# A sparse mixture-of-experts stage: surplus row blocks unrolled beside the first block, or one pipelined body per expert in nested block loops

**Trace summary.** The page is one execution under the profiler, slowest core; times in us unless marked ns, Lnnn a source line. Parts: engine busy times, 40 slices in busy tenths (PEclk is TensorE's granted clock), DMA queues, the critical chain, the costliest instruction groups (busy, mean ns, idle before and its releaser), DMA issues.

```text
span 1300.3 us, 22619 instructions
## 1 busy us (share of the span) xinstructions
PE 1151.0 (89%) x8992; PEld 804.4 (62%) x8993; DVE 484.0 (37%) x1089; ACT 245.7 (19%) x564; POOL 236.7 (18%) x160
## 2 busy tenths in 40 slices
PE   7999989998999999999998999777888667788776
PEld 5646489998448878888868885533444333444432
DVE  2203155567662614342564312422332212333224
ACT  1302023332001211064111101211111101111112
POOL 0460056888770000000102000300000000000000
PEclk9899999999999999999998999989999878999888
DMA  9337737653437454432443095699999999599996
GB/s 341 130 129 299 284 131 291 244 208 129 143 133 238 130 194 171 152 130 83 112 130 130 1 369 217 227 373 401 429 430 428 428 427 428 242 429 429 429 428 252
DMA packets 88169, 334.86 MB, mean 258 GB/s; under 512 B 24353, under 2 KB 25505, under 8 KB 72882
## 3 DMA queue, kind: packets, MB, share of 16 engines
q1 hardware_dynamic: 71488, 331.83, 65.2%
q10 hardware_dynamic: 16626, 2.24, 1.1%
HBM read 332.22 MB, written 1.84 MB: 257 GB/s over the span
## 4 chain that ended last, share of the span: by engine, by line
PE 73%; DMA 16%; DVE 5%; issue 4%; ACT 1%; POOL 0%; SPq 0%; DVEq 0%
PE ps L539 18%; PE ps L1207 10%; PE ps L708 8%; DMA main<-in_w_up 8%; DMA main<-in_w_gate 5%; PE ps L777 5%; PE ps L549 4%; PE ps L594 4%; PE ps L1224 3%; PE ps L1093 2%; DMA main<-in_l_ffn_w_up 2%; PE ps L1187 2%; PE ps L1160 1%; PE ps L970 1%; DMA main<-in_l_gla_w_out 1%
## 5 line engine op out<-in xcount | busy, mean ns | idle before, releaser
L1207 PE MATMUL ps<-main 128*32 128x256 f32 x2176 | 182.2, 423 | 77.9 <-issue 39.5
L539 PE MATMUL ps<-main 128*128 128x256 f32 x1088 | 239.4, 382 | 0.0
L539 PEld LDWEIGHTS ps<-main 128*128 128x128 f32 x1088 | 207.5, 191 | 32.7 <-issue 4.6
L1207 PEld LDWEIGHTS ps<-main 128*32 128x32 f32 x2176 | 93.2, 121 | 165.0 <-issue 114.6
L708 PE MATMUL ps<-main 128*128 128x128 f32 x1232 | 140.5, 276 | 4.5 <-DMA main<-in_l_ffn_w_up 2.0
L708 PEld LDWEIGHTS ps<-main 128*128 128x128 f32 x1232 | 138.5, 192 | 6.5 <-issue 3.5
L2190 DVE TENSOR_TENSOR main<-main,ps 64x256 f32<-64x256 f32 x34 | 14.4, 423 | 203.0 <-ACT main L1590 127.6
L777 PE MATMUL ps<-main 128*128 128x512 f32 x154 | 68.2, 605 | 3.6 <-DVE main L1773 3.6
L1224 PE MATMUL ps<-main 128*32 128x256 f32 x1088 | 65.8, 381 | 4.9 <-ACT main L1596 3.5
L1902 DVE SCALAR_TENSOR_TENSOR main<-ps,cols,main 128x255 f32<-128x255 f32 (+2 forms) x72 | 33.0, 480 | 69.7 <-ACT main L1451 68.0
L549 PE MATMUL ps<-main 128*128 128x512 f32 x128 | 55.6, 594 | 0.7 <-DVE main L1985 0.6
(11 more groups left out here) (386 smaller groups left out, 1421.9 us busy)
## 6 DMA issues: line engine op xcount, KB each, us to landing
main<-in_w_up SPq DMA_DIRECT2D x32, 2048.0 KB, 23.6
main<-in_w_gate SPq DMA_DIRECT2D x32, 2048.0 KB, 19.1
main<-in_w_down SPq DMA_DIRECT2D x32, 2048.0 KB, 26.5
main<-in_w_in SPq DMA_DIRECT2D x15, 2048.0 KB, 7.9
main<-in_w_ada SPq DMA_DIRECT2D x12, 2048.0 KB, 9.9
main<-in_l_ffn_w_up SPq DMA_DIRECT2D x22, 1024.0 KB, 4.8
main<-in_l_gla_w_in SPq DMA_DIRECT2D x6, 2048.0 KB, 17.6
main<-in_l_ffn_w_down SPq DMA_DIRECT2D x11, 1024.0 KB, 5.1
```

What stands on the lines that cost most here:

```text
L539: m = pe.matmul(ps[:, banks[m4 // 2], (m4 % 2) * T:(m4 % 2) * T + T], chunk8(n)[:, k, m4 * P:(m4 + 1) * P], act[:, k, :], start=(k == 0), ...
L1207: m = pe.matmul(ps[q * SLOTS:(q + 1) * SLOTS, 5, 0:T], rows[:, k, :], w, start=(k == 0), stop=(k == KD - 1))
```

**Timings so far.**

| | us |
|---|---|
| median of 3 runs | 1297.34 |
| lowest, highest | 1293.72, 1301.68 |
| profiled execution | 1302.08 |
| its span | 1300.3 |
| TensorE busy | 1151.0 |
| VectorE busy | 484.0 |
| ScalarE busy | 245.7 |
| queue q1 (loads), share of 16 DMA engines | 65.2% |

**Reference program.**

```python
def hier_moe(h, w_route_grp, w_route_exp, w_gate, w_up, w_down):
    p_grp = softmax(xt @ w_route_grp)            # 4 groups, best one taken
    top_gp, g_idx = lax.top_k(p_grp, 1)
    in_grp = ...                                 # logits of the group's 8 experts
    top_pe, e_local = lax.top_k(softmax(in_grp), 2)
    gates = top_pe / sum(top_pe) * top_gp
    ...                                          # rows sorted by expert
    hb = silu(xb @ w_gate[e]) * (xb @ w_up[e])   # 1024 -> 512
    yb = hb @ w_down[e]                          # 512 -> 1024
    ...                                          # out[token] += gate * yb

x = layer_norm(alpha * x + (1.0 + gt2) * hier_moe(x * (1.0 + sc2) + sh2, ...), ln_g[1], ln_b[1])
```

**Change tried.** One block body per expert on each engine. The body stands in three nested loops over blocks: `a` in 0..1, `c` in a..2a, `b` in c..c (for c below 2) or c..7 (for c = 2), each with a test `count > . * SLOTS`; so block 0 is one pass, block 1 a second, later ones the third level. Counts are clamped to at least 1. In each body the next block (of this expert or the first of the next) is gathered between gate/up and the hidden rows. The slot is freed by the count of blocks done: SyncE reads the counts itself, adds the number of blocks, and waits on `gate_up_done` and `down2_done`; `gate_up_free`, `expert_done`, `placed` and the drain are gone. Outputs stay in quarters: one VectorE product `y_quarters` over 128 x 256, and each block is placed in the following block's body by eight products that contract 32 rows of one quarter each, from four groups of partitions into banks 0 to 3; bank q now holds quarter q of both token halves. The weighted selection is written four times side by side, so that its turn has a copy in every group. Warm-up products go from 12 to 4, the gate row is broadcast by quarters, Silu's table is loaded ahead, the final norm and the stores are regrouped.

```diff
-            keep_warm(12, 3)
+            keep_warm(4, 3)
...
-            for k in range(KD):
-                m = pe.matmul(ps[:, 6 + k // 4, (k % 4) * P:(k % 4 + 1) * P], mod[:, 40 + k:41 + k].broadcast_to([P, P]), ident, start=True, stop=True)
+            for t in range(2):
+                for q in range(4):
+                    n = 40 + 2 * q + t
+                    m = pe.matmul(ps[q * SLOTS:(q + 1) * SLOTS, 7, T + t * P:T + (t + 1) * P], mod[:, n:n + 1].broadcast_to([P, SLOTS]), ident, start=True, stop=True)
...
+            def load_expert(e, s):
+                count = sp.value_load(count_i[0:1, bass.ds(e - NSLOT, 1)], min_val=1, max_val=T)
+                sp.reg_add(done, done, (count + SLOTS - 1) >> 5)
+                blocks = sp.snap(done)
+                sp.wait_ge(S["gate_up_done"], blocks * 2)
                 load_matrix(e, s, 0)
                 load_matrix(e, s, 1)
+                sp.wait_ge(S["down2_done"], blocks)
                 load_matrix(e, s, 2)
...
+            def place(n, last=False):
+                pe.wait_ge(S["y_scaled"], n + 1)
+                pe.wait_ge(S["selgT_ready"], n + 1)
                 for j in range(NT):
+                    for q in range(4):
+                        rows = slice(q * SLOTS, (q + 1) * SLOTS)
+                        m = pe.matmul(ps[:, q, j * T:(j + 1) * T], selgT[rows, j * P:(j + 1) * P], y_quarters[rows, :],
+                                      start=False, stop=last, skip_group_check=True)
...
+            def pe_block(s, uses, parted):
                 n = pe.snap(blocks)
                 pe.wait_ge(S[f"gate_up{s}_loaded"], uses * (16 if s == PARTED else 32))
                 if not parted:
                     up_loaded(s, uses)
+                pe.wait_ge(S["xs_ready"], n + 1)
+                gate_up(s, (0, 1) if parted else (0, 1, 2, 3))
+                gather(n + 1)
+                if parted:
+                    up_loaded(s, uses)
+                    gate_up(s, (2, 3))
+                turn_hidden(n)
+                place(n)
+                turn_selection(n)
+                turn_gathered(n + 1)
+                pe.wait_ge(S[f"downs{s}_loaded"], uses * 16)
+                down(s, n)
+
+            def pe_expert(e, s, uses, parted=False):
+                count = pe.value_load(count_i[0:1, bass.ds(e, 1)], min_val=1, max_val=T)
+                with pe.Fori(0, 2) as a:
+                    with pe.If(count > a * SLOTS):
+                        with pe.Fori(a, 2 * a + 1) as c:
+                            with pe.If(count > c * SLOTS):
+                                with pe.Fori(c, c + 1 + (c >> 1) * (T // SLOTS - 3)) as b:
+                                    with pe.If(count > b * SLOTS):
+                                        pe_block(s, uses, parted)
...
+            place(pe.snap(blocks), last=True)
```

ScalarE and VectorE, in the same nest, but as one body in one loop over all 32 experts:

```diff
+            def act_block():
                 n = act.snap(blocks)
                 act.wait_ge(S["gate_up_done"], n * 2 + 1)
                 act.activation(gact, ps[0:2 * SLOTS, 5, 0:T], ACT.Silu).then_inc(S["gate_act"], 1)
+                copy_gathered(n + 1)
                 act.wait_ge(S["h_turned"], n + 1)
                 act.activation(hidT, ps[:, 5, T:2 * T].rearrange("p (t c) -> p t c", t=2)[:, :, 0:2 * SLOTS], ACT.Copy).then_inc(S["hT_ready"], 1)
+                copy_selection(n)
                 act.reg_add(blocks, blocks, 1)
...
+            def dve_block(e, b, count):
                 n = dve.snap(blocks)
+                more = (count - (b + 1) * SLOTS + T - 1) >> 8
+                select((e + 1 - more).with_bounds(min_val=0, max_val=NE), ((b + 1) * SLOTS * more).with_bounds(min_val=0, max_val=T - SLOTS))
                 dve.wait_ge(S["gate_act"], n + 1)
                 dve.wait_ge(S["gate_up_done"], n * 2 + 2)
                 dve.tensor_tensor(hrows[0:2 * SLOTS, :], gact, ps[2 * SLOTS:P, 5, 0:T], ALU.mult).then_inc(S["h_ready"], 1)
+                select_weighted(e, b * SLOTS, n)
+                take_gathered(n + 1)
                 dve.wait_ge(S["down2_done"], n + 1)
+                dve.tensor_tensor(y_quarters, ps[:, 7, 0:T], gt_quarters, ALU.mult).then_inc(S["y_scaled"], 1)
                 dve.reg_add(blocks, blocks, 1)
...
+            act.activation(rooted, eps, ACT.Silu)
...
+            act.wait_ge(S["experts_summed"], 1)
+            for h in range(2):
+                if h == 1:
+                    act.wait_ge(S["last_half_read"], 1)
+                act.activation(by_quarter(sums[:, h * HALF:(h + 1) * HALF], 2), summed(1, 2 * h, 2), ACT.Identity, accum_out=lsum[:, h:h + 1]).then_inc(S["sums_copied"], 1)
...
+            dve.wait_ge(S["experts_summed"], 1)
+            for h in (1, 0):
+                if h == 0:
+                    dve.wait_ge(S["sums_copied"], 1)
+                for q in range(2 * h, 2 * h + 2):
+                    m = dve.bn_stats(out=last_parts[:, q, :], in_=ps[:, q, 0:T])
...
+            centre(0, summed(0, 0, 4))
             finish(0)
+            centre(1, by_quarter(sums, 4))
             finish(1)
```

More of the change, by code:

```diff
@@ L1146, in _, with gather, turn_gathered @@
             pe.wait_ge(S["tables_ready"], 2)
[L1148 to L1157, removed]
+            blocks = pe.alloc_register("pe_blocks")
+            pe.reg_mov(blocks, 0)
+            def gather(n):
+                pe.wait_ge(S["sel_ready"], n + 1)
                 for j in range(NT):
                     for q in range(4):
-                        m = pe.matmul(ps[q * SLOTS:(q + 1) * SLOTS, 4, 0:T], sel[s][:, j, :], x[:, j, q * T:(q + 1) * T], start=(j == 0), stop=(j == 1))
-                        if frees is not None and j == 0 and q == 0:
-                            m.then_inc(frees, 1)
+                        m = pe.matmul(ps[q * SLOTS:(q + 1) * SLOTS, 4, 0:T], sel[:, j, :], x[:, j, q * T:(q + 1) * T], start=(j == 0), stop=(j == 1))
                 m.then_inc(S["xs_done"], 1)
-                pe.reg_add(gathers, gathers, 1)
-            def turn_gathered():
-                pe.wait_ge(S["xrows_ready"], pe.snap(gathers))
+            def turn_gathered(n):
+                pe.wait_ge(S["xrows_ready"], n + 1)
                 for t in range(2):
@@ L1285, in _ @@
                 for g in range(NSLOT):
-                    pe_expert(i * NSLOT + PEELED + g, (PEELED + g) % NSLOT, i + (1 if g == 0 else 2), g == 0, g == NSLOT - 1)
-            turn_selection(selg3, pe.snap(blocks) + 2)
-            pe.wait_ge(S["yexp_ready"], pe.snap(blocks) * 4 + 3)
-            pe.wait_ge(S["selgT_ready"], pe.snap(places) + 1)
-            for j in range(NT):
-                for half in range(2):
-                    pe.matmul(ps[:, 2 * j + half, :], selgT[:, j * P:(j + 1) * P], y3[:, half * HALF:(half + 1) * HALF],
-                              start=False, stop=True, skip_group_check=True).then_inc(S["experts_summed"], 1)
+                    pe_expert(i * NSLOT + PEELED + g, (PEELED + g) % NSLOT, i + (1 if g == 0 else 2), g == NSLOT - 1)
+            place(pe.snap(blocks), last=True)
         @block.scalar
@@ L2142, in _, with rank_slots @@
             dve.wait_ge(S["tables_ready"], 2)
-            blocks, gathers, turns = (dve.alloc_register(n) for n in ("dve_blocks", "dve_gathers", "dve_turns"))
-            for r in (blocks, gathers, turns):
-                dve.reg_mov(r, 0)
-            def rank_slots(e, b):
-                slots = consts[:, bass.ds(CONSTS["slot"][0] + b * SLOTS, SLOTS)]
+            blocks = dve.alloc_register("dve_blocks")
+            dve.reg_mov(blocks, 0)
+            def rank_slots(e, first):
+                slots = consts[:, bass.ds(CONSTS["slot"][0] + first, SLOTS)]
```

321 lines of the change are left out of this document (113 added, 208 removed).

**Effect.** New time over old: 0.9833, so faster.

The changed kernel takes 1275.23 us in the median of four runs (1273.42 to 1277.72), the old one 1298.17 beside it (1293.72 to 1301.68): a ratio of 0.9833 [0.9811, 0.9855], faster by 22.9 us where 17.8 were forecast. The profiled executions are 1274.91 and 1302.08 us, 27.2 apart. Of that, 6.4 us lie in code that did not change: the last projection before routing issues its weights at 742.33 us instead of 748.72.

The account below looks back on a forecast made before the run. The prediction took the weight stream to bound the kernel; start -2.0, early hole -3.0, late hole -13.0 and tail +0.2 gave -17.8 us, from 1297.34 to 1279.5, range 1273 to 1291 (own bounds 1274 to 1286).

Parts of the forecast that it names:

- The bound: Expert stage: the weight stream at 428 GB/s sets the pace, 14.7 us per expert, more than TensorE's 8.8 to 12.3.
- late hole: Stream dry 13.5 us around 1106 to 1120, from unpipelined surplus blocks of two large experts; 13.0 saved, 8.5 to 13.5.
- early hole: Stream loses 6.1 us between 846 and 902 from first-pass TensorE stalls at jumps over never-run bodies; 3.0 saved.
- chain of dates: Forecast times of both large experts' blocks, with the loads waiting for their slots issued at 1077 and 1099 us.
- Start: Start of the weight stream: fewer warm-ups (1.7 us) and first load after gate/up alone (0.3), 2.0 earlier, 0 to 2.5.
- Place: Placing a block's output by eight products in four row groups and four banks takes 1.1 us.
- the other end (3.6): Upper bound for the new place: 3.6 us, as the old place took for the same 2048 columns one after another.
- rival 1: Places run one after another (3.6 us), first-pass stalls stay; blocks 13.8 us, about -6 us, 1291; chance 0.13.
- Length of a block: TensorE's time for a new block: 8.8 + 1.1 + 0.4 + 1 = 11.3 us, between 10.3 and 14.8.
- Tail: After the last expert: place ends 2.7 us earlier, statistics and norm later (+2.9); together +0.2, between -1 and +6.
- Rival 2: Only the late hole closes, start or tail give back more than thought: -10 us, 1287; chance 0.15.
- Rival 3: Jumps cost TensorE a fresh instruction fetch every block: 15.3 us a block, 65 us later, 1362; chance 0.10.

Follow-up runs that it names:

- experiment 1: Old kernel with counts cut at 32, so no surplus block runs though its code stays: 1283.88 us against 1295.95, ratio 0.9913.
- Experiments 1 and 2: Old kernel with counts cut at 32, 1283.88 us; then also with the never-run surplus bodies removed from TensorE, ScalarE and VectorE, 1274.81 us, ratio 0.9843.
- experiment 4: Old kernel with four warm-up products in place of twelve, nothing else: 1307.09 us, ratio 1.0073.
- experiment 7: Changed kernel with a never-run body of 208 TensorE instructions (52 products) ahead of each expert's nest: 1299.63 us, ratio 1.0026.
- experiment 8: Changed kernel with idle products after every down projection: twelve (2.89 us) 1332.37 us, thirty-two 1483.21 us in one execution, four (1.10 us) 1282.93 us.
- experiment 6: Changed kernel with a never-run body of 264 TensorE instructions (66 products) ahead of each expert's nest: 1488.83 us, ratio 1.15.
- experiment 5: Old kernel with four warm-up products, the other eight put back behind the second routing product: 1295.88 us, ratio 0.999.

**Why the prediction was right, point by point.**

- **The bound and the late hole** were right. 13.0 us were taken; the trace shows 13.5 gone and experiment 1 gives 12.1 for it, with an early hole 2.6 larger. The chain of dates came out early: the loads were forecast for 1077 and 1099 and went out at 1060.17 and 1080.37. In the changed kernel A starts at 1045.23 instead of 1060.15, 14.9 us sooner (6.4 of chance, 1.6 of the start and 6.1 of the early hole make 14.1 of it), and from there A+3's issue comes 14.9 us later against the 17 forecast.
- **The early hole** is the mis-sized term. "If the stalls go (+6.1), if they stay (-3): I take 3.0." The stalls went, the hole with them: 6.1. Experiments 1 and 2 show that the bodies which are jumped over, the prediction's cause, make the hole, and price them at 9.1 us there; that it is the jump that stalls, as the prediction has it, is not shown (experiment 4 moves the stalls with the same jumps, experiment 7 has them in the midst of gate/up). Halving between two cases gave a number that neither would have given.
- **Start:** 2.0 forecast, 1.6 seen. The first gate/up came 1.2 us earlier net of chance, after a wait of 0.88 us for VectorE that was 0.32 before. Experiment 4 shows the 1.7 us of the eight calls, and that in the old kernel the same edit cost 11 us by what it did to the code behind, which the term's range (0 to 2.5) didn't hold. That the changed kernel had no such stall is luck as far as the prediction goes.
- **Place:** 1.1 taken, 1.15 measured, the other end (3.6) is out, and rival 1 with it. The length agrees with what the Trainium skill (TensorEngine Tiling (Array Packing), Restrictions and Gotchas) says of row tiles in different banks. Whether they would have run one after another in one bank wasn't tried. The other half of that sentence of the prediction, that a change of tiling mode drains the engine, stands on the same page of the Trainium skill under Key Properties. No idle time is listed at these changes (turn of the hidden rows 1051.63 to 1052.07, place from 1052.00), so no drain is to be seen here.
- **Length of a block:** 11.3 forecast, 12.7 measured over a turn, inside the bounds 10.3 to 14.8. Rival 1's block, priced at 13.8 and under the stream's 14.7, would by the measured turn have been 15.2 and over it. Unparted blocks are 9.4 and 10.9. Two parts were left out: the parted block of 16.4, which works its halves in a row and its gate half at a granted clock of 0.66 (so for most of it at the lower of the two levels, 1.2 GHz, after 2.18 us of issue; the up half at 1.00), and that the nest's tests come to TensorE only at a change of expert, 2.15 us for the 1.3 to 1.8 before. It cost nothing, as 12.7 still lies under 14.7, but it is why another 2.9 us cost 57 in experiment 8.
- **Tail:** place earlier, statistics later, both nearly to the tenth. Down starts 2.56 us after the end of the up half (1256.34 to 1258.90), for 1.42 before: +1.14 (forecast +1.15). From down's end to place 0.65 for 1.79: -1.14 (-1.25). From the last place to the last finish 7.95 us, forecast 8.4, before 5.1. The stores take 0.6 less. Net about -0.3 for +0.2.
- **Rival 2** (only the late hole closes) fell with the early hole. **Rival 3** did not happen in the kernel, but fetches in steady turns can be had: experiment 6 puts them at +213 us, more than the 65 forecast for it, at 56 instructions more per expert than a version that doesn't refetch (experiment 7). The changed kernel's loop is about 900 TensorE instructions by my count, the old one's about 1,600: so, if it is size that decides, the old one stood close to the edge.

Sum by the trace: -1.6 - 6.1 - 13.5 - 0.3 = -21.5 us, for 20.8 between the profiles net of chance and 22.9 between the medians.

**What to carry to other kernels.**

When loads bound a stage, look for the windows in which they don't flow, and price a change by these as long as every engine stays below the stream's pace: here -21.5 us came from two holes and the start, while a slower TensorE turn (33.9 to 38.1 us) and much less work on VectorE and ScalarE changed nothing measurable. Code that is never executed is a cost of its own: taking it out gave 9 us, putting 264 instructions in took 213. Before a block is made longer, add up a whole turn, its irregular member too, and hold it against the stream's time per expert.

**What the runs showed of the hardware that was not expected.**

- Moving code by 32 instructions, with eight products fewer to run, cost 11 us (experiment 4), and with the count restored further on the old time was back (experiment 5). The stalls, 3.5 to 8.0 us, stand in the first pass. Busy loads aren't needed for one: the 3.47 of experiment 4 stands at 8 GB/s (828 to 831 us), the old kernel's 5.52 before 861.03 at 429. In late turns the same places show 1.2 to 2.6.
- There is an edge in loop size: 40 packets of instructions at some 1,520 to 1,550 instructions per turn, 123 at some 1,700. The old kernel's loop, 1,560 to 1,626 by the same count, fetched 41. Just where it lies, and whether it is size or position, no run here separates.
- What the fetch itself takes in a first-pass stall, and why the fifth block's lasted 7.98 us in experiment 4 and 4.13 in the old kernel, stays open: the instruction packets weren't read one by one.
